# A hybrid decoder layer on one core: the stretch between output projection and up projection, with the next weight tile rounded in two halves, half of the mean of squares summed on TensorE, and the last residual group split

## The chip, the cores and the metric

The kernel runs on one core of a Trainium2 chip. The metric is device microseconds for one execution of the whole layer, lower is better; the time given is the median of the runs.

## The reference

One inference step of one decoder layer for 256 prompt tokens and 64 sample tokens (T = 320 columns), model width 2048, all in float32. What touches the change is the residual step after the mixer and the first product of the feed-forward part:

```python
mixed = (jax.nn.sigmoid(ga) * (o_a @ w_a) + jax.nn.sigmoid(gb) * (o_hg @ w_b)) @ w_o
x1 = x + rmsnorm(mixed, ln2)
ffn, new_conv = conv_ffn(rmsnorm(x1, ln3), conv_buf, w_up, cw, cb, w_dn)
y = x1 + rmsnorm(ffn, ln4)
```

`rmsnorm(x, w)` is `x * rsqrt(mean(x * x) + 1e-6) * w` over the 2048 features. `conv_ffn` multiplies by `w_up` (2048 x 11264), runs a causal convolution of width 3, a gated GELU and the product with `w_down`.

## The kernel before, in words

Activations lie feature-major: 16 tiles of 128 features (index `k`, `KT` = 16), each 128 partitions x 320 tokens. Every large product is made of three TensorE matmuls in a rounded format: operand and weight are each split in a high part (`hH`, `whi`) and a low part (`hL`, `wlo`), and `gemm` issues `whi*hH`, `whi*hL`, `wlo*hH` for each of 16 feature tiles, 48 matmuls for one weight tile of 2048 x 128. SyncE loads a weight tile into one of two `raw` slots, ScalarE copies it to `whi` in two halves of 8 feature tiles (`split` in the scalar block, L632 and L634), VectorE subtracts to get `wlo`, also in two halves (L1106), and TensorE waits for each half (`lo_ready`). Weight tiles are numbered through the program; `N_OUT` and `N_FFN` are the first ones of the output and of the up projection. A split of tile n+2 waits until the gemm of tile n is done (`used`), since it goes into the same slot.

The order of every engine's work is written out by hand. Between the last gemm of the output projection and steady up projection it is this:

- ScalarE squares and scales the last output tile (L982, L983), runs a dummy square root that brings its table in (L991), takes the square root of the token means (L993), copies the convolution history (L996), makes `whi` of tile N_FFN+1 (`split_after(N_OUT + KT - 1)`), and then for each k writes `hH` (L1002) and the square `xsq` (L1003) of the new residual.
- VectorE finishes the statistics (`root_tokens`), clears `sqs` (L1509), then goes through `RES_GROUPS`: for each group of feature tiles it scales `y1` by the root that TensorE spread over the partitions in PSUM bank 2 (L1518), makes the low parts `hL` of the group before (`h_low`, L1505), waits for itself and adds to `x1` (L1523). Before the group that begins at tile 4 it makes `wlo` of tile N_FFN+1. `arrived(k)` tells ScalarE how many groups must be there for tile k. Behind the loop come the tree of sums over the 16 tiles of `xsq` (`square_sum`, L1494: 8, 4, 2, 1 tiles wide) with the `wlo` of the next two weight tiles between, then `root_rows`, which makes the reciprocal for the second norm (`rsu`, L1499 and L1501); ScalarE takes its root (L1018). The first use of `rsu` is L1553, where the first up-projected tile is scaled.
- TensorE transposes the history, spreads the root (`root_rows`), and then runs the first two up tiles side by side: feature tile k of weight tile N_FFN as soon as `hL` of k is there, and feature tile k-6 (`LAG`) of weight tile N_FFN+1 beside it. `IDLE` adds `keep_busy` products, matmuls of constants into bank 7, after k = 1, 3, 7 and 11. Then it runs 12 feature tiles of weight tile N_FFN+2, the product of a matrix of 1/2048 with the summed squares, the other 4, and waits for `mean_v` (the reciprocal) before tile N_FFN+3. From tile N_FFN+4 on a loop (`turn`) takes over; its `wlo` comes behind the whole first convolution on VectorE.

Of the kernel before, what the change touches and what calls it, by code (L numbers as in the profile page):

```python
# [25 lines left out]
KT = D // P  # L26
# [89 lines left out]
def turns(eng, times, turn, count=None):  # L116


    start = count.n if count else 0
    turn(0)  # L120
    per = count.n - start if count else 0
    if times == 2:
        turn(1)
        return
    with eng.Fori(1, times) as j:
        if count:
            count.n = j * per + start
        turn(j)
    if count:
        count.n = start + times * per  # L130
# [7 lines left out]
def layer(nc, a, o, xt_dram, gate_dram):  # L138
# [163 lines left out]
    def c_(name):  # L302
        return cst[:, CP[name]]
# [58 lines left out]
        S(n) for n in ("y_fin", "yt_ps", "yt_ok", "nc_ps", "nc_ok", "y_out", "copy_out"))  # L362

    RES_GROUPS = ((0, 1), (1, 2), (2, 4), (4, 8), (8, 12), (12, 16))

    def arrived(k):

        return 1 + sum(k >= k1 for _, k1 in RES_GROUPS)

    def up_bank(i, s):  # L370

# [11 lines left out]
    with nc.Block() as block:  # L383
# [240 lines left out]
        def _(act):  # L624
            A = Count(act, ac_c)

            def split(n, half, slot):

                act.wait_ge(loaded[slot][0], half * 16 + 16)
                if not isinstance(n, int) or n >= 2:  # L630
                    act.wait_ge(used, n - 1)
                act.activation(whi[:, slot, 0:8], raw[:, slot, 0:8], ACT.Copy).then_inc(hi_ready, 1)  # L632
                act.wait_ge(loaded[slot][1], half * 16 + 16)
                act.activation(whi[:, slot, 8:16], raw[:, slot, 8:16], ACT.Copy).then_inc(hi_ready, 1)  # L634

            def split_after(n, i=None, per=0):

                if n + 2 < N_ALL:
                    m = n + 2
                    if i is None:  # L640
                        split(m, m // 2, m % 2)
                    else:
                        split(i * per + m, i * (per // 2) + m // 2, m % 2)
# [342 lines left out]
                        split_after(N_OUT + u, j, 2)  # L986

            turns(act, KT // 2 - 1, turn)
            turn(KT // 2 - 1)

            act.activation(stat[:, 7:8], stat[:, 7:8], ACT.Sqrt)  # L991
            act.wait_ge(mean_v, 1)
            act.activation(stat[:, 3:6], stat[:, 3:6], ACT.Sqrt).then_inc(rstd_ok, 1)  # L993
            for i in range(4):
                act.wait_ge(hist_ps, i + 1)
                act.activation(hist[:, :, 4 * i:4 * i + 4],  # L996
                               ps[:, 3 + i, 0:4 * 2 * FT].rearrange("p (b f) -> p f b", b=4), ACT.Copy
                               ).then_inc(hist_ok, 1)
            split_after(N_OUT + KT - 1)
            for k in range(KT):  # L1000
                act.wait_ge(x_new, arrived(k))
                act.activation(hH[:, k, :], x1[:, k, :], ACT.Copy, scale=ln[:, 2, k:k + 1]).then_inc(h2h, 1)  # L1002
                act.activation(xsq[:, k, :], x1[:, k, :], ACT.Square).then_inc(x_sq, 1)  # L1003

# [92 lines left out]
        def _(dve):  # L1097
            V = Count(dve, dv_c)
            TT, TS, STT = dve.tensor_tensor, dve.tensor_scalar, dve.scalar_tensor_tensor

            def split(n, slot):

                for w in range(2):
                    rows = slice(8 * w, 8 * w + 8)
                    dve.wait_ge(hi_ready, n * 2 + (w + 1))
                    TT(wlo[:, slot, rows], raw[:, slot, rows], whi[:, slot, rows].bitcast(F32), ALU.subtract  # L1106
                       ).then_inc(lo_ready, 1)

            def split_after(n, i=None, per=0):
                if n + 2 < N_ALL:  # L1110
                    split(n + 2 if i is None else i * per + (n + 2), n % 2)
# [377 lines left out]
            def square_sum(half):  # L1489

                dve.wait_ge(x_sq, KT)
                if half < 8:
                    dve.wait_ge(x_add, {4: 1, 2: 2, 1: 3}[half])
                TT(xsq[:, 0:half, :], xsq[:, 0:half, :], xsq[:, half:2 * half, :], ALU.add).then_inc(x_add, 1)  # L1494

            def root_rows():

# [8 lines left out]
                    ).then_inc(h2l, 1)  # L1506

            root_tokens(1)
            V.add(dve.memset(sqs[:], 0.0))  # L1509
            dve.wait_ge(free[0], R_FFN // 2)  # L1510
            dve.wait_ge(free[1], R_FFN // 2)
            dve.wait_ge(x1_in, 64)
            dve.wait_ge(root_ps, 1)
            done = 0
            for k0, k1 in RES_GROUPS:
                if k0 == 4:
                    split_after(N_OUT + KT - 1)
                V.add(TT(y1[:, k0:k1, :], y1[:, k0:k1, :], ps[:, 2:3, 0:T].to_broadcast([P, k1 - k0, T]), ALU.mult))  # L1518
                for k in range(done, k0):
                    h_low(k)  # L1520
                done = k0
                V.sync()
                TT(x1[:, k0:k1, :], x1[:, k0:k1, :], y1[:, k0:k1, :], ALU.add).then_inc(x_new, 1)  # L1523
# [3 lines left out]
            dve.wait_ge(hist_ok, 4)  # L1527
            dve.wait_ge(h2l, KT)
            V.add(dve.memset(ue[:, :, :, 0:2], 0.0))
            V.sync()  # L1530
            n0, r0, i0 = N_FFN, R_FFN, 0
            for part, cnt in enumerate(PARTS):
                def turn(j):
                    for par in range(2):
# [5 lines left out]
                        for s in range(2):  # L1540
                            col = i + s * FT
                            if not later(i) and s == 0:
                                square_sum(8)
                                split_after(n0)
                                square_sum(4)
                                square_sum(2)
                                square_sum(1)
                                split_after(n0 + 1)
                                root_rows()
                                dve.wait_ge(rstd_ok, 2)  # L1550
                            dve.wait_ge(used, j * 4 + (n0 + 2 * par + s + 1))
                            bank = up_bank(i, s)
                            V.add(TT(ue[:, par, s, 2:2 + SEQ], ps[:, bank, 0:SEQ], rsu[:, 0:SEQ], ALU.mult))  # L1553
                            TT(ue[:, par, s, 2 + SEQ:UW].rearrange("p (b c) -> p b c", b=DB)[:, :, 2:],
                               ps[:, bank, SEQ:T].rearrange("p (b c) -> p b c", b=DB),
                               rsu[:, SEQ:T].rearrange("p (b c) -> p b c", b=DB), ALU.mult).then_inc(free[s], 1)
                            if later(i):
                                if not final(j, par, s):
                                    split_after(n0 + 2 * par + s, j, 4)
                            dve.wait_ge(u_ev, i * 2 + (s + 1))  # L1560
                            V.add(STT(cc[:, s, :], ue[:, par, s, 1:UW - 1], conv[:, 1, ds(col, 1)], cc[:, s, :],
                                      ALU.mult, ALU.add))
                            V.sync()
                            STT(cc[:, s, :], ue[:, par, s, 2:UW], conv[:, 2, ds(col, 1)], cc[:, s, :],
                                ALU.mult, ALU.add).then_inc(c_ok, 1)
                            V.add(dve.tensor_copy(newc[:, ds(col, 1), :].rearrange("p o (b c) -> p (o b) c", b=NSEQ),
                                                  ue[:, par, s, UW - 90:UW].rearrange("p (b c) -> p b c", b=NSEQ)[:, :, 8:]))
# [62 lines left out]
        def _(pe):  # L1630
# [449 lines left out]
                        gemm(j * 2 + (N_OUT + u), (N_OUT + u) % 2, ps[:, u, 0:T], mH, mL, all16)  # L2080

            turns(pe, KT // 2, turn)
            def keep_busy(times, bank=0):

                for i in range(times):
                    product(ps[:, bank, 0:T], c_("mean_d"), cst[:, 0:T])

            def mean_tokens():

# [27 lines left out]
            for part, cnt in enumerate(PARTS):  # L2117
# [6 lines left out]
                    gemm(n0 + s, (n0 + s) % 2, ps[:, s, 0:T], hH, hL, all16[k0:k1], done=(k1 == KT),  # L2124
                         start=(k0 == 0), stop=(k1 == KT))

                IDLE = {1: 1, 3: 5, 7: 2, 11: 2}
                if part == 0:
                    for s in range(2):
                        pe.wait_ge(free[s], r0 // 2)  # L2130
                    for k in range(KT):
                        pe.wait_ge(h2l, k + 1)
                        first(k, k + 1, 0)
                        if k >= LAG:
                            first(k - LAG, k - LAG + 1, 1)
                        if k in IDLE:
                            keep_busy(IDLE[k], 7)
                    first(KT - LAG, KT, 1)
                    pe.wait_ge(hist_ok, 4)
                    gemm(n0 + 2, n0 % 2, ps[:, up_bank(1, 0), 0:T], hH, hL, all16[:12], done=False, stop=False)  # L2140
                    pe.wait_ge(x_add, 4)
                    product(ps[:, 7, 0:T], c_("mean_d"), xsq[:, 0, :]).then_inc(mean_ps, 1)
                    gemm(n0 + 2, n0 % 2, ps[:, up_bank(1, 0), 0:T], hH, hL, all16[12:], start=False)
                    pe.wait_ge(mean_v, 2)
                    gemm(n0 + 3, (n0 + 1) % 2, ps[:, up_bank(1, 1), 0:T], hH, hL, all16)
                    with pe.Fori(2, cnt) as i:
                        turn(i)
                else:
                    turns(pe, cnt, turn)
# [124 lines left out]
```

## Time and profile before

| | us |
|---|---|
| median of 3 runs | 2031.95 |
| lowest and highest run | 2031.69, 2032.03 |
| span of the profiled execution, first to last instruction | 2027.7 |
| median of the runs less that span | 4.25 |
| TensorE matmuls busy in the span | 1978.6 (98%) |
| VectorE busy | 1101.8 (54%) |
| ScalarE busy | 841.0 (41%) |

The profile gives the profiled execution's span and no device time of its own, so the line with 4.25 stands for what lies around it. Times in the profile are microseconds from the span's start. Busy TensorE time counts matmuls that overlap, so a full share says that it never ran dry and not that it ran at its best. The stretch of the change lies between 1042 and 1095 us. Each row of a timeline is a start, a duration from first start to last end, the engine, the line, the operation with its output and inputs, the count of merged instructions, and in brackets how long the engine sat idle before it and what it then waited for.

### The profile page before, as it was taken

To read this page: it belongs to the slowest core of one execution; us is meant where nothing else is said; L and a number is where in the kernel's file an instruction comes from. 1 tells how busy PE (TensorE), PEld (TensorE's weight loads), DVE (VectorE), ACT (ScalarE), POOL (GpSimd) and SP (SyncE) were. 2 spreads that over 40 slices of the span, in tenths; PEclk is the share of its full clock that TensorE was granted. 3 is DMA by queue.
4 is the path that set the end of the run, shared out by engine and by line. 5 is a ranking of instruction groups with operands and counts; after the bars stand their busy time and mean duration, and the time that the engine had idled before them with its cause. 6 is when DMAs were issued, how large, how long until landed. Compare 5 with 4: busy or idle time off the path is not lost.

```text
span 2027.7 us, 36353 instructions
## 1 busy us (share of the span) xinstructions
PE 1978.6 (98%) x13585; PEld 1935.2 (95%) x13585; DVE 1101.8 (54%) x1963; ACT 841.0 (41%) x1346; POOL 120.8 (6%) x186
## 2 busy tenths in 40 slices
PE   7999999988999999999989999999999999999997
PEld 6999999988999999999989999999999999999996
DVE  5322563323666765654357666534666644566655
ACT  6332564334344443543354444323444433344443
POOL 2710101110000000110000000000000000000001
PEclk8999999999999999999999999999999999999997
DMA  7997646776554654776754555555555555555452
GB/s 229 236 272 187 161 110 167 192 222 168 133 151 129 166 145 129 203 192 170 190 132 118 152 145 145 151 153 152 145 145 151 152 153 145 146 151 153 125 157 82
DMA packets 545996, 324.71 MB, mean 160 GB/s; under 512 B 12753, under 2 KB 535426, under 8 KB 545272
## 3 DMA queue, kind: packets, MB, share of 16 engines
q1 hardware_dynamic: 520976, 272.14, 50.3%
q0 software_dynamic: 11200, 41.29, 7.0%
q10 hardware_dynamic: 13736, 10.14, 1.7%
q8 instruction: 55, 0.90, 0.2%
q14 instruction: 29, 0.24, 0.0%
HBM read 305.01 MB, written 22.04 MB: 161 GB/s over the span
## 4 chain that ended last, share of the span: by engine, by line
PE 91%; DVE 3%; DMA 2%; ACT 2%; issue 1%; SPq 0%; ACTq 0%; POOL 0%; DVEq 0%; POOLq 0%
PE ps L1641 82%; PE ps L1632 7%; DMA raw<-in_w_in 1%; DVE wlo L1106 1%; PE ps L2193 1%; DMA xtok<-in_x_prompt 1%; PE ps L1854 0%; ACT hH L1002 0%; ACT hf L675 0%; DVE xsq L1494 0%; PE ps L1800 0%; DVE x L1523 0%; ACT whi L632 0%; DMA sg<-merge_gates 0%; DVE hf L1136 0%
## 5 line engine op out<-in xcount | busy, mean ns | idle before, releaser
L1641 PE MATMUL ps<-hH,whi 128*128 128x320 f32 x2752 | 869.6, 316 | 14.1 <-DVE hL L1505 5.1
L1106 DVE TENSOR_TENSOR wlo<-raw,whi 128x1024 fp32r<-128x1024 f32 x504 | 595.1, 1222 | 509.3 <-ACT whi L632 490.9
L1641 PE MATMUL ps<-hH,wlo 128*128 128x320 f32 x2752 | 852.0, 310 | 0.0
L1641 PE MATMUL ps<-hL,whi 128*128 128x320 f32 x2752 | 851.7, 309 | 0.0
L1641 PEld LDWEIGHTS ps<-hH,whi 128*128 128x128 f32 x2752 | 518.7, 188 | 27.7 <-issue 13.0
L632 ACT ACTIVATE whi<-raw 128x1024 fp32r<-128x1024 f32 x253 | 268.0, 1059 | 621.6 <-PE ps L1641 601.3
L1641 PEld LDWEIGHTS ps<-hL,whi 128*128 128x128 f32 x2752 | 518.9, 189 | 1.0
L1641 PEld LDWEIGHTS ps<-hH,wlo 128*128 128x128 f32 x2752 | 518.2, 188 | 0.0
L634 ACT ACTIVATE whi<-raw 128x1024 fp32r<-128x1024 f32 x253 | 264.4, 1045 | 18.9 <-DMA raw<-in_w_in 18.7
L1641 PE MATMUL ps<-aH,whi 128*128 128x320 f32 x704 | 218.1, 310 | 1.1 <-DVE wlo L1106 1.1
L1641 PE MATMUL ps<-aH,wlo 128*128 128x320 f32 x704 | 217.5, 309 | 0.0
L1641 PE MATMUL ps<-aL,whi 128*128 128x320 f32 x704 | 217.5, 309 | 0.0
L1641 PEld LDWEIGHTS ps<-aH,whi 128*128 128x128 f32 x704 | 132.2, 188 | 1.5 <-issue 1.3
L1641 PEld LDWEIGHTS ps<-aL,whi 128*128 128x128 f32 x704 | 132.2, 188 | 0.0
L1641 PEld LDWEIGHTS ps<-aH,wlo 128*128 128x128 f32 x704 | 132.2, 188 | 0.0
L1553 DVE TENSOR_TENSOR ue<-ps,rsu 128x256 f32<-128x256 f32 x88 | 37.3, 423 | 104.7 <-PE ps L1641 103.2
L1641 PE MATMUL ps<-oH,whi 128*128 128x320 f32 x256 | 79.3, 310 | 0.6 <-DVE wlo L1106 0.6
L1641 PE MATMUL ps<-oL,whi 128*128 128x320 f32 x256 | 79.1, 309 | 0.0
L1641 PE MATMUL ps<-oH,wlo 128*128 128x320 f32 x256 | 79.1, 309 | 0.0
L1641 PE MATMUL ps<-mH,whi 128*128 128x320 f32 x256 | 79.1, 309 | 0.0
L1641 PE MATMUL ps<-mL,whi 128*128 128x320 f32 x256 | 79.1, 309 | 0.0
L1641 PE MATMUL ps<-mH,wlo 128*128 128x320 f32 x256 | 79.1, 309 | 0.0
(301 smaller groups left out, 1793.9 us busy)
## 6 DMA issues: line engine op xcount, KB each, us to landing
raw<-in_w_up SPq DMA_DIRECT2D x176, 512.0 KB, 4.7
raw<-in_w_in SPq DMA_DIRECT2D x170, 512.0 KB, 5.0
raw<-in_w_down SPq DMA_DIRECT2D x80, 512.0 KB, 4.6
raw<-in_w_out SPq DMA_DIRECT2D x32, 512.0 KB, 4.6
w_buf<-in_cmp_w SPq DMA_DIRECT2D x32, 256.0 KB, 5.3
raw<-in_w_branch_a SPq DMA_DIRECT2D x16, 512.0 KB, 4.5
raw<-in_w_branch_b SPq DMA_DIRECT2D x16, 512.0 KB, 5.1
merge_gates<-mgate ACTq DMA_DIRECT2D x32, 160.0 KB, 2.1
```

What stands on the lines that cost most here:

```text
L632: act.activation(whi[:, slot, 0:8], raw[:, slot, 0:8], ACT.Copy).then_inc(hi_ready, 1)
L634: act.activation(whi[:, slot, 8:16], raw[:, slot, 8:16], ACT.Copy).then_inc(hi_ready, 1)
L1106: TT(wlo[:, slot, rows], raw[:, slot, rows], whi[:, slot, rows].bitcast(F32), ALU.subtract).then_inc(lo_ready, 1)
L1553: V.add(TT(ue[:, par, s, 2:2 + SEQ], ps[:, bank, 0:SEQ], rsu[:, 0:SEQ], ALU.mult))
L1632: return pe.matmul(out, lhsT, rhs, start=start, stop=stop, skip_group_check=True)
L1641: ins = pe.matmul(out, ww[:, slot, w, :], xx[:, k, :], start=(start and q == 0 and p_ == 0), stop=(stop and q == last and p_ == 2), skip_g ...
L2193: ins = pe.transpose(ps[0:m, 3 + k % 4, i * P:i * P + P], acc[:, k, i * P:i * P + m], ident)
```

## The change

It does six things, all between the two projections.

1. The dummy square root of ScalarE moves ahead of the last turn of the output projection.
2. Weight tile N_FFN+1 is rounded in halves at other places: on ScalarE the first half ahead of the wait for the token statistics, the second right behind the square root; on VectorE the first half behind `root_tokens` and the second ahead of the group that begins at tile 2.
3. The clearing of `sqs` moves behind the residual loop.
4. The last residual group of four tiles becomes two of two (`SUM_GROUPS`).
5. TensorE adds the squares of tiles 0 to 7 into bank 7, one product for each, in place of the `keep_busy` products after k = 1, 3, 7 and 11. VectorE's tree covers tiles 8 to 15 alone (widths 4, 2, 1), and the last product adds its result.
6. That last product comes after 9 feature tiles of weight tile N_FFN+2 (12 before), and the wait for `mean_v` before tile N_FFN+3 is gone.

```diff
     RES_GROUPS = ((0, 1), (1, 2), (2, 4), (4, 8), (8, 12), (12, 16))
+    SUM_GROUPS = ((0, 1), (1, 2), (2, 4), (4, 8), (8, 12), (12, 14), (14, 16))
...
             turns(act, KT // 2 - 1, turn)
+            act.activation(stat[:, 7:8], stat[:, 7:8], ACT.Sqrt)
             turn(KT // 2 - 1)
 
-            act.activation(stat[:, 7:8], stat[:, 7:8], ACT.Sqrt)
+            split(N_FFN + 1, (N_FFN + 1) // 2, (N_FFN + 1) % 2, (0,))
             act.wait_ge(mean_v, 1)
             act.activation(stat[:, 3:6], stat[:, 3:6], ACT.Sqrt).then_inc(rstd_ok, 1)
+            split(N_FFN + 1, (N_FFN + 1) // 2, (N_FFN + 1) % 2, (1,))
             for i in range(4):
                 act.wait_ge(hist_ps, i + 1)
...
-            split_after(N_OUT + KT - 1)
             for k in range(KT):
-                act.wait_ge(x_new, arrived(k))
+                act.wait_ge(x_new, arrived(k, SUM_GROUPS))
...
             def square_sum(half):
 
                 dve.wait_ge(x_sq, KT)
-                if half < 8:
-                    dve.wait_ge(x_add, {4: 1, 2: 2, 1: 3}[half])
-                TT(xsq[:, 0:half, :], xsq[:, 0:half, :], xsq[:, half:2 * half, :], ALU.add).then_inc(x_add, 1)
+                if half < 4:
+                    dve.wait_ge(x_add, {2: 1, 1: 2}[half])
+                at = KT // 2
+                TT(xsq[:, at:at + half, :], xsq[:, at:at + half, :], xsq[:, at + half:at + 2 * half, :], ALU.add
+                   ).then_inc(x_add, 1)
...
             root_tokens(1)
-            V.add(dve.memset(sqs[:], 0.0))
+            split(N_FFN + 1, (N_FFN + 1) % 2, (0,))
...
-            for k0, k1 in RES_GROUPS:
-                if k0 == 4:
-                    split_after(N_OUT + KT - 1)
+            for k0, k1 in SUM_GROUPS:
+                if k0 == 2:
+                    split(N_FFN + 1, (N_FFN + 1) % 2, (1,))
...
             V.add(dve.memset(ue[:, :, :, 0:2], 0.0))
+            V.add(dve.memset(sqs[:], 0.0))
...
-                                square_sum(8)
+                                square_sum(4)
                                 split_after(n0)
-                                square_sum(4)
                                 square_sum(2)
                                 square_sum(1)
                                 split_after(n0 + 1)
...
-                IDLE = {1: 1, 3: 5, 7: 2, 11: 2}
...
-                        if k in IDLE:
-                            keep_busy(IDLE[k], 7)
+                        if k < KT // 2:
+                            pe.wait_ge(x_sq, k + 1)
+                            product(ps[:, 7, 0:T], c_("mean_d"), xsq[:, k, :], start=(k == 0), stop=False)
                     first(KT - LAG, KT, 1)
                     pe.wait_ge(hist_ok, 4)
-                    gemm(n0 + 2, n0 % 2, ps[:, up_bank(1, 0), 0:T], hH, hL, all16[:12], done=False, stop=False)
-                    pe.wait_ge(x_add, 4)
-                    product(ps[:, 7, 0:T], c_("mean_d"), xsq[:, 0, :]).then_inc(mean_ps, 1)
-                    gemm(n0 + 2, n0 % 2, ps[:, up_bank(1, 0), 0:T], hH, hL, all16[12:], start=False)
-                    pe.wait_ge(mean_v, 2)
+                    gemm(n0 + 2, n0 % 2, ps[:, up_bank(1, 0), 0:T], hH, hL, all16[:9], done=False, stop=False)
+                    pe.wait_ge(x_add, 3)
+                    product(ps[:, 7, 0:T], c_("mean_d"), xsq[:, KT // 2, :], start=False).then_inc(mean_ps, 1)
+                    gemm(n0 + 2, n0 % 2, ps[:, up_bank(1, 0), 0:T], hH, hL, all16[9:], start=False)
```

VectorE, from the reciprocal of the token statistics to the scaling of the first group of four; L numbers of the kernel before:

```order
L1487 RECIPROCAL stat<-stat 128x3
L1509 MEMSET sqs 128x320
L1518 TENSOR_TENSOR y_137<-y_137,ps 128x320
L1523 TENSOR_TENSOR x_142<-x_142,y_137 128x320
L1518 TENSOR_TENSOR y_137<-y_137,ps 128x320
L1505 SCALAR_TENSOR_TENSOR hL<-x_142,prm,hH 128x320
L1523 TENSOR_TENSOR x_142<-x_142,y_137 128x320
L1518 TENSOR_TENSOR y_137<-y_137,ps 128x640
L1505 SCALAR_TENSOR_TENSOR hL<-x_142,prm,hH 128x320
L1523 TENSOR_TENSOR x_142<-x_142,y_137 128x640
L1106 TENSOR_TENSOR wlo<-raw,whi 128x1024 x2
L1518 TENSOR_TENSOR y_137<-y_137,ps 128x1280
```

The same place in the changed kernel:

```order
L1489 RECIPROCAL stat<-stat 128x3
L1108 TENSOR_TENSOR wlo<-raw,whi 128x1024
L1522 TENSOR_TENSOR y_137<-y_137,ps 128x320
L1527 TENSOR_TENSOR x_142<-x_142,y_137 128x320
L1522 TENSOR_TENSOR y_137<-y_137,ps 128x320
L1509 SCALAR_TENSOR_TENSOR hL<-x_142,prm,hH 128x320
L1527 TENSOR_TENSOR x_142<-x_142,y_137 128x320
L1108 TENSOR_TENSOR wlo<-raw,whi 128x1024
L1522 TENSOR_TENSOR y_137<-y_137,ps 128x640
L1509 SCALAR_TENSOR_TENSOR hL<-x_142,prm,hH 128x320
L1527 TENSOR_TENSOR x_142<-x_142,y_137 128x640
L1522 TENSOR_TENSOR y_137<-y_137,ps 128x1280
```

One half of `wlo` took the place of the clearing of `sqs`, and the other stands one group earlier, ahead of the group of two.

VectorE, from the last group of the residual to the end of the tree of squares, before:

```order
L1518 TENSOR_TENSOR y_137<-y_137,ps 128x1280
L1505 SCALAR_TENSOR_TENSOR hL<-x_142,prm,hH 128x320 x4
L1523 TENSOR_TENSOR x_142<-x_142,y_137 128x1280
L1505 SCALAR_TENSOR_TENSOR hL<-x_142,prm,hH 128x320 x4
L1529 MEMSET ue 128x4x2
L1537 COPY ue<-hist 128x8x2 x2
L1494 TENSOR_TENSOR xsq<-xsq 128x2560
L1106 TENSOR_TENSOR wlo<-raw,whi 128x1024 x2
L1494 TENSOR_TENSOR xsq<-xsq 128x1280
L1494 TENSOR_TENSOR xsq<-xsq 128x640
L1494 TENSOR_TENSOR xsq<-xsq 128x320
```

And in the changed kernel, from the second scaling of the split group on:

```order
L1522 TENSOR_TENSOR y_137<-y_137,ps 128x640
L1509 SCALAR_TENSOR_TENSOR hL<-x_142,prm,hH 128x320 x2
L1527 TENSOR_TENSOR x_142<-x_142,y_137 128x640
L1509 SCALAR_TENSOR_TENSOR hL<-x_142,prm,hH 128x320 x2
L1533 MEMSET ue 128x4x2
L1534 MEMSET sqs 128x320
L1542 COPY ue<-hist 128x8x2 x2
L1497 TENSOR_TENSOR xsq<-xsq 128x1280
L1108 TENSOR_TENSOR wlo<-raw,whi 128x1024 x2
L1497 TENSOR_TENSOR xsq<-xsq 128x640
L1497 TENSOR_TENSOR xsq<-xsq 128x320
```

The last add of four tiles became two of two with low parts between them, the clearing of `sqs` came in, and the add of eight tiles is gone.

TensorE at the first two feature tiles of the up projection, before:

```order
L1632 MATMUL ps<-cst 128x320 x4
L1641 MATMUL ps<-hH,whi 128x320
L1641 MATMUL ps<-hL,whi 128x320
L1641 MATMUL ps<-hH,wlo 128x320
L1641 MATMUL ps<-hH,whi 128x320
L1641 MATMUL ps<-hL,whi 128x320
L1641 MATMUL ps<-hH,wlo 128x320
L1632 MATMUL ps<-cst 128x320
```

And in the changed kernel:

```order
L1636 MATMUL ps<-cst 128x320 x4
L1645 MATMUL ps<-hH,whi 128x320
L1645 MATMUL ps<-hL,whi 128x320
L1645 MATMUL ps<-hH,wlo 128x320
L1636 MATMUL ps<-xsq,cst 128x320
L1645 MATMUL ps<-hH,whi 128x320
L1645 MATMUL ps<-hL,whi 128x320
L1645 MATMUL ps<-hH,wlo 128x320
L1636 MATMUL ps<-xsq,cst 128x320
```

A product with `xsq` now stands behind every feature tile up to k = 7; the products of constants alone are gone from there on.

## Rows read from the trace of the kernel before

**Rows 1.** Timeline of TensorE, 1056 to 1095 us.

```profile
1056.05 0.41 PE L1641 MATMUL ps<-hH,whi 128*128 128x320 f32 x1 [3.63 <-DVE hL L1505]
...
1057.60 3.93 PE L1632 MATMUL ps<-cst 128*128 128x320 f32 x10
1061.12 0.55 PE L1641 MATMUL ps<-hH,whi 128*128 128x320 f32 x1
...
1076.04 0.39 PE L1641 MATMUL ps<-hH,whi 128*128 128x320 f32 x1
...
1081.39 0.70 PE L1632 MATMUL ps<-xsq,cst 128*128 128x320 f32 x2
...
1084.87 0.42 PE L1641 MATMUL ps<-hH,whi 128*128 128x320 f32 x1 [1.02 <-DVE rsu L1501]
...
1094.41 0.42 PE L1641 MATMUL ps<-hH,whi 128*128 128x320 f32 x1 [2.24 <-DVE wlo L1106]
```

**Rows 2.** Busy time by windows: PE, PEld, DVE, ACT, POOL, clock as share, DMA, GB/s.

```profile
1057.00:1058.00 1.00, 1.00 (x4) 0.93 (x4) 1.00 (x2) 0.10 (x1) 0.00 (x0) 0.50 1.09 320
...
1060.00:1061.00 1.00, 1.00 (x5) 0.75 (x4) 0.74 (x3) 1.00 (x4) 0.00 (x0) 1.00 0.00 0
```

**Rows 3.** Timeline of VectorE, 1044 to 1062 us.

```profile
1044.78 0.18 DVE L1487 RECIPROCAL stat<-stat 128x3 f32<-128x3 f32 x1
...
1046.83 0.49 DVE L1518 TENSOR_TENSOR y<-y,ps 128x320 f32<-128x320 f32 x1 [1.54 <-PE ps L1632]
...
1048.98 0.55 DVE L1505 SCALAR_TENSOR_TENSOR hL<-x,prm,hH 128x320 fp32r<-128x320 f32 x1 [0.73 <-ACT hH L1002]
...
1051.04 0.82 DVE L1523 TENSOR_TENSOR x<-x,y 128x640 f32<-128x640 f32 x1
1051.78 2.35 DVE L1106 TENSOR_TENSOR wlo<-raw,whi 128x1024 fp32r<-128x1024 f32 x2
1054.05 1.48 DVE L1518 TENSOR_TENSOR y<-y,ps 128x1280 f32<-128x1280 f32 x1
...
1061.40 1.49 DVE L1523 TENSOR_TENSOR x<-x,y 128x1280 f32<-128x1280 f32 x1
```

**Rows 4.** Timeline of ScalarE, 1043 to 1069 us.

```profile
1043.00 0.52 ACT L983 ACTIVATE y<-ps,prm 128x320 f32<-128x320 f32 x1
1043.54 1.28 ACT L991 ACT_TABLE_LOAD   x1
...
1044.99 0.21 ACT L993 ACTIVATE stat<-stat 128x3 f32<-128x3 f32 x1
1045.10 1.51 ACT L996 ACTIVATE hist<-ps 128x352 f32<-128x352 f32 x4
1046.47 1.08 ACT L632 ACTIVATE whi<-raw 128x1024 fp32r<-128x1024 f32 x1
...
1048.37 0.58 ACT L1002 ACTIVATE hH<-x,prm 128x320 fp32r<-128x320 f32 x1
...
1067.95 0.56 ACT L1002 ACTIVATE hH<-x,prm 128x320 fp32r<-128x320 f32 x1 [1.67 <-DVE x L1523]
...
1068.78 0.55 ACT L1002 ACTIVATE hH<-x,prm 128x320 fp32r<-128x320 f32 x1
```

**Rows 5.** Timeline of VectorE, 1066 to 1086 us.

```profile
1066.43 1.49 DVE L1523 TENSOR_TENSOR x<-x,y 128x1280 f32<-128x1280 f32 x1
...
1070.99 0.55 DVE L1505 SCALAR_TENSOR_TENSOR hL<-x,prm,hH 128x320 fp32r<-128x320 f32 x1 [0.26 <-ACT hH L1002]
...
1071.94 2.82 DVE L1494 TENSOR_TENSOR xsq<-xsq 128x2560 f32<-128x2560 f32 x1
...
1076.95 3.01 DVE L1494 TENSOR_TENSOR xsq<-xsq 128x1280 f32<-128x1280 f32 x3
...
1082.14 0.48 DVE L1499 TENSOR_SCALAR rsu<-ps 128x320 f32<-128x320 f32 x1
...
1085.35 0.42 DVE L1553 TENSOR_TENSOR ue<-ps,rsu 128x256 f32<-128x256 f32 x1 [0.54 <-ACT rsu L1018]
```

More of the change, by code:

```diff
@@ L364, in layer, with arrived @@
     RES_GROUPS = ((0, 1), (1, 2), (2, 4), (4, 8), (8, 12), (12, 16))
-    def arrived(k):
-        return 1 + sum(k >= k1 for _, k1 in RES_GROUPS)
+    SUM_GROUPS = ((0, 1), (1, 2), (2, 4), (4, 8), (8, 12), (12, 14), (14, 16))
+    def arrived(k, groups=RES_GROUPS):
+        return 1 + sum(k >= k1 for _, k1 in groups)
     def up_bank(i, s):
@@ L625, in _, with split @@
             A = Count(act, ac_c)
[L627 to L634, printed above, removed]
+            def split(n, half, slot, parts=(0, 1)):
+                for w in parts:
+                    act.wait_ge(loaded[slot][w], half * 16 + 16)
+                    if w == 0 and (not isinstance(n, int) or n >= 2):
+                        act.wait_ge(used, n - 1)
+                    act.activation(whi[:, slot, 8 * w:8 * w + 8], raw[:, slot, 8 * w:8 * w + 8], ACT.Copy
+                                   ).then_inc(hi_ready, 1)
             def split_after(n, i=None, per=0):
@@ L1099, in _, with split @@
             TT, TS, STT = dve.tensor_tensor, dve.tensor_scalar, dve.scalar_tensor_tensor
-            def split(n, slot):
-                for w in range(2):
+            def split(n, slot, parts=(0, 1)):
+                for w in parts:
                     rows = slice(8 * w, 8 * w + 8)
@@ L2082, in _, with keep_busy @@
             turns(pe, KT // 2, turn)
-            def keep_busy(times, bank=0):
+            def keep_busy(times):
                 for i in range(times):
-                    product(ps[:, bank, 0:T], c_("mean_d"), cst[:, 0:T])
+                    product(ps[:, 0, 0:T], c_("mean_d"), cst[:, 0:T])
             def mean_tokens():
```

## The prediction

> **What bounds the kernel now.** I read the timeline of TensorE first, since that engine is busy for 98% of the span and every microsecond it stands still is paid at the end. In the stretch of the change it stands still three times that matter: 3.63 us for the low part of the third feature tile, 1.02 us for the reciprocal of the second norm, and 2.24 us for the low part of weight tile N_FFN+4 [rows 1]. From 1061.12 to 1081.39 it has no such gap. So it is not one engine that bounds this place but a chain which changes engine: VectorE and ScalarE up to the low parts, TensorE through the two side-by-side up tiles and 12 feature tiles of the third, and from the product of the squares (1081.39) on VectorE and ScalarE again: reciprocal, root, first convolution, and only then the `wlo` that TensorE waits for at 1094.41. The last wait is the one that ends late. The convolution chain has one input from this stretch, `rsu`. The 9.06 us from its first use at 1085.35 [rows 5] to TensorE's start at 1094.41 [rows 1] are a chain of dependent steps that the change does not touch. What the change is worth is therefore how much earlier `rsu` comes; behind 1094.41 TensorE is fed without a gap of this size, so that is kept to the end.
>
> The views in order: TensorE's timeline for the gaps, the windows for its clock, then VectorE's and ScalarE's timelines for who is late at each step. All times below are the last digits of 10xx in the profiled execution; the sum is made against its span of 2027.7 us and taken off the median 2031.95, on the assumption that the 4.25 us around the span stay.
>
> **The change part by part.**
>
> *Where the clock stood.* TensorE's granted clock was at half, the 1.2 GHz level, between 1057 and 1058, and full again by 1060 to 1061 [rows 2]. It fell behind the 3.63 us of standing still that end at 1056.05, and rose while TensorE worked without a pause, on the matmuls from 1056.05 and on ten records of constants (five `keep_busy` products) that took 3.93 us [rows 1].
>
> *The first half of `wlo` (gain 0 by itself, 1.13 where it is taken away).* VectorE is idle for 1.54 us ahead of the first scaling at 46.83, which waits for TensorE's root, and clears `sqs` in the time before [rows 3]. Two halves of `wlo` cost 2.27 us of VectorE's time (51.78 to the next start at 54.05), so one costs 1.13 [rows 3]. Put behind the reciprocal (44.78 + 0.18) it runs from 44.97 to 46.19 and ends 0.6 us before 46.83: hidden. If TensorE's root came earlier the cover would shrink, but TensorE's part ahead of it is not changed. ScalarE can deliver: the table load of 1.28 us moves away from 43.54 into the time when ScalarE waits for the last output tile, so `whi` starts at about 43.41 and is done by 44.5, ahead of the root at 44.99, which waits for VectorE's reciprocal and is not delayed [rows 4]. Moving the load gains nothing directly for that reason: the reciprocal ended at 44.96, when the load was just over.
>
> *ScalarE's first `hH` (gain 0.49).* Before, ScalarE made both `whi` halves behind the history, and the first `hH` started at 48.37 although the first group had been added at 47.85 [rows 3, 4]. Now one half lies before the root, the second runs from about 45.10 to 46.16, and the four history copies (1.51 us) end near 47.6. `hH` starts at 47.88. VectorE's first low part, which waited 0.73 us for it at 48.98, starts at 48.49.
>
> *The second half* still costs 1.13 in VectorE's row, now one group earlier. With 0.49 from `hH` and 1.13 from the half that moved, everything on VectorE from the group at tile 4 on comes 1.62 us earlier: the add at 61.40 [rows 3] goes to 59.78.
>
> *The split group (loss 0.45).* ScalarE needs 0.83 us for each k (67.95, 68.78) [rows 4] and is the slower one. From the add at 59.78: `hH` of tile 11 starts 3.98 later as before, its `hL` at 64.34, the next add starts at 64.81 and takes 0.82 like the other two-tile add [rows 3], so `hH` of tile 12 starts at 65.66 and of 13 at 66.49. `hL` of 13 starts at 67.07, the last add at 67.54, `hH` of tile 14 at 68.39, and `hL` of tiles 14 and 15 at 68.97 and 69.80. Unsplit, the last `hL` would come 1.62 before 70.99 [rows 5], at 69.37. So tiles 12 and 13 come earlier and 14 and 15 later, and the last low part is 0.43 later than it need be.
>
> *TensorE through the two up tiles (gain 1.9).* 36 matmuls of the third tile took from 76.04 to 81.39, so 0.147 each, six 0.88 [rows 1]. A low part is visible to TensorE 0.80 after its start (0.55 and 0.25 for the first matmul). In the changed kernel tile 4 starts at 58.3; from there to tile 11 it has 7.9 us of work with the four products of squares (0.41 each, as the ten constant records of 3.93 at partly half clock bound from above), and it arrives at tile 14 near 68.8. It waits for `hL` of tile 14 until 69.77, does 14, 15 and the 18 lagging matmuls, and is through at 74.2. Before it started the next weight tile at 76.04. Its `wlo` must be there: half the tree (a four-tile add of 1.5 us from 71.0, where an eight-tile add took 2.82 [rows 5]) ends at 72.5, so the first half is ready at 73.7. Covered by 0.5. The products replace `keep_busy` work and add nothing; the eight lie in waits or ahead of tile 14, where 0.9 us of slack is left.
>
> *The last product after 9 tiles (gain 1.34).* 27 matmuls take 4.0, so it starts at 78.2 instead of 81.39: 3.2 us earlier in all. The tree must be ready: its last two adds end at 76.1. VectorE must be free: the second `wlo` ends at 78.4, and the product's result comes at 78.9. `rsu` is therefore started at 78.95 instead of 82.14 [rows 5], **3.2 us earlier**. If TensorE were even earlier, VectorE would bound this at 78.4, a gain of 3.75.
>
> *The wait for `mean_v`.* Its 1.02 us [rows 1] are given back at once: TensorE runs tile N_FFN+3 from 81.8 to 88.9 and then waits for `wlo` of N_FFN+4 until 91.2, some 2.3 us as before. Value nothing. *Clearing `sqs`* later costs 0.33 in front of the half tree, inside the cover of 0.5.
>
> Sum: 0.49 + 1.13 − 0.45 for the last low part; 0.7 more at the end of the up tiles (1.84 there, since before TensorE came to tiles 14 and 15 behind a backlog and then waited for the `wlo` that ended at about 76); 1.34 for the earlier product. That is 3.2 us, and 2031.95 − 3.2 = **2028.8**.
>
> *A rule against it.* In the rows above the clock fell when TensorE had stood still and rose only under work. The Trainium skill, TensorE: Matmul & The Clock Gate, Part 1, says that "the default state is throttled, and activity releases the throttle", so that sparse work would not bring the clock back. The trace agrees in so far as it shows one fall and one rise.
>
> **The rivals.**
>
> *Clock low all through (slower).* The change takes away the constants behind k = 1 and 3 and puts one short product behind each k, with 1.7 to 2.4 us of waiting between groups up to 58.3. At half clock a matmul takes at most twice as long. The slack at tile 14 (0.9 us) and the gain (3.2) are used up when the low level lasts some 8 us beyond 58.3. If it lasts to the end of the up tiles, the 14 us of work become at most 28 and end at 86.3 instead of 74.2; with the 3.2 gained elsewhere that is 9 us behind the kernel before, **2041** at worst, and half of that for half the stretch. For it: fewer fillers. Against it: the longest standstill shrinks from 3.63 to about 2.4 us, and before, the low level ended during work as dense as what follows 58.3. The skill's sentence above, taken alone, speaks for this rival.
>
> *TensorE late at the end of the up tiles (smaller gain).* One low stretch as long as the one seen (some 3.4 us) that falls on 68 to 74 costs 1.7 us of which nothing is hidden: gain 1.5, **2030.4**. It would also come about if the products with `xsq` break the flow of the rounded matmuls by more than the constants did.
>
> *VectorE bounds, TensorE early.* If TensorE's wait at tile 14 is shorter than worked out, or the split group costs nothing, the gain goes to the bound of 3.75, **2028.2**. Over 4.06 us it would have to shorten VectorE's own chain too.
>
> *The edit does not do it.* If the first scaling at 46.83 is delayed by the half `wlo` (cover 0.6), or `raw` of the tile is not there for ScalarE's early half, the 1.13 is lost and the first half of the chain keeps its length; with the later product alone the gain is about **2.0**, 2030.0. No DMA is added, and the tile is loaded well before.
>
> **How the numbers follow.** 0.2% is 4.06 us, about what a measurement of this kernel can tell from no change. Forecast 0.70 (2028.3 to 2029.3), VectorE bounds 0.12, smaller gains by the clock or by a lost cover 0.14, clock low throughout 0.04. The range from 2028.0 to 2030.1 takes in the bound by VectorE on one side and most of the smaller gains on the other. Faster by over 0.2% needs more than 4.06 us where I find a bound at 3.75: 0.08. Slower by over 0.2% is the first rival: 0.03. Within 0.2%: 0.89.
>
> **What would show it.** Right: `hL` of the first tile near 48.5; the add of tiles 8 to 11 at 59.8; the last `hL` near 69.8; the last product near 78.2; the reciprocal right behind; no gap for `rsu` on TensorE but one of about 2.3 us for `wlo` near 91. Wrong: a half clock behind 60; VectorE waiting for ScalarE's `whi`; a gap on TensorE before tile N_FFN+2; a last gap much shorter than 2.2 us with an unchanged end.

## The result, and the profile after

| | us |
|---|---|
| changed kernel, median of 20 runs (lowest, highest) | 2028.15 (2024.74, 2031.42) |
| kernel before beside it, median of 20 runs (lowest, highest) | 2031.36 (2028.54, 2035.53) |
| ratio, with its 95% interval | 0.9982 [0.9976, 0.9989] |
| span of the profiled execution of the changed kernel | 2026.9 |

The two medians lie 3.21 us apart. The ratio, taken over all runs, stands for 3.7 us less, its interval for 2.2 to 4.9. The interval does not reach 1, so the change is faster, by a little under 0.2%.

One execution differs from the next by several microseconds, so the two profiles are compared over two pieces, each between two marks. The **way** runs from the start of ScalarE's last square of the output projection (`sq<-ps`, 1042.66 in the kernel before) to TensorE's first matmul of weight tile N_FFN+4; the **rest** runs from there to the end of the span. Before, the way is 1094.41 − 1042.66 = 51.75 us and the rest 933.29. After, the marks are 1045.26 and 1093.62: way **48.36**, rest 933.28. The way is 3.39 shorter and the rest is the same. The profiled execution of the changed kernel came to the first mark 2.60 us later; this is why the spans differ by 0.8 only. Of the change, only the moved table load lies ahead of that mark, and a second profile of the changed kernel reached it at 1042.89, so these 2.60 us differ from execution to execution.

VectorE's timeline of the changed kernel, from the token statistics to the first scaled tile, has these rows; subtract 2.60 to hold them against [rows 3, 5]:

```profile
1047.38 0.18 DVE L1489 RECIPROCAL stat<-stat 128x3 f32<-128x3 f32 x1
1047.47 1.19 DVE L1108 TENSOR_TENSOR wlo<-raw,whi 128x1024 fp32r<-128x1024 f32 x1
1049.43 0.49 DVE L1522 TENSOR_TENSOR y<-y,ps 128x320 f32<-128x320 f32 x1 [0.77 <-PE ps L1636]
...
1051.07 0.55 DVE L1509 SCALAR_TENSOR_TENSOR hL<-x,prm,hH 128x320 fp32r<-128x320 f32 x1 [0.23 <-ACT hH L1004]
...
1062.35 1.49 DVE L1527 TENSOR_TENSOR x<-x,y 128x1280 f32<-128x1280 f32 x1
...
1072.36 0.55 DVE L1509 SCALAR_TENSOR_TENSOR hL<-x,prm,hH 128x320 fp32r<-128x320 f32 x1 [0.26 <-ACT hH L1004]
...
1073.67 1.48 DVE L1497 TENSOR_TENSOR xsq<-xsq 128x1280 f32<-128x1280 f32 x1
1075.07 2.35 DVE L1108 TENSOR_TENSOR wlo<-raw,whi 128x1024 fp32r<-128x1024 f32 x2
1077.34 1.42 DVE L1497 TENSOR_TENSOR xsq<-xsq 128x640 f32<-128x640 f32 x2
1078.67 2.35 DVE L1108 TENSOR_TENSOR wlo<-raw,whi 128x1024 fp32r<-128x1024 f32 x2
1081.35 0.49 DVE L1503 TENSOR_SCALAR rsu<-ps 128x320 f32<-128x320 f32 x1 [0.33 <-PE ps L1636]
...
1084.57 0.42 DVE L1557 TENSOR_TENSOR ue<-ps,rsu 128x256 f32<-128x256 f32 x1 [0.54 <-ACT rsu L1020]
```

The half `wlo` lies in the idle time ahead of the first scaling, which still waits for TensorE. The wait of VectorE for the first `hH` fell from 0.73 us to 0.23. The reciprocal's first step waits 0.33 us for TensorE, so TensorE bounds it and VectorE is close behind.

TensorE's timeline of the changed kernel at its waits and products:

```profile
1054.41 0.42 PE L1645 MATMUL ps<-hH,whi 128*128 128x320 f32 x1 [1.30 <-DVE hL L1509]
...
1057.01 0.42 PE L1645 MATMUL ps<-hH,whi 128*128 128x320 f32 x1 [1.34 <-DVE hL L1509]
...
1060.73 0.41 PE L1645 MATMUL ps<-hH,whi 128*128 128x320 f32 x1 [1.50 <-DVE hL L1509]
...
1072.16 0.41 PE L1645 MATMUL ps<-hH,whi 128*128 128x320 f32 x1 [0.69 <-DVE hL L1509]
...
1080.62 0.70 PE L1636 MATMUL ps<-xsq,cst 128*128 128x320 f32 x2
...
1093.62 0.41 PE L1645 MATMUL ps<-hH,whi 128*128 128x320 f32 x1 [2.19 <-DVE wlo L1108]
```

The wait of 3.63 us of [rows 1] became short ones, and the wait of 1.02 us for `rsu` is gone. The last one is there as before, 2.19 us for `wlo` of tile N_FFN+4, and it stands at the end of the shortened chain.

### The profile page after: what moved, and what is told of

It is laid out like the page before. It is cut to its first block, busy times and chain, and to the rows that moved or that the text cites. A ratio compares the mean times of both kernels' runs of the same rounds, so it can differ in the third digit from the quotient of the medians.

```text
span 2026.9 us, 36344 instructions
## 1 busy us (share of the span) xinstructions
PE 1977.0 (98%) x13581; PEld 1934.3 (95%) x13581; DVE 1098.7 (54%) x1964; ACT 841.5 (42%) x1346; POOL 120.8 (6%) x186
## 4 chain that ended last, share of the span: by engine, by line
PE 92%; DVE 3%; DMA 2%; ACT 2%; issue 1%; POOL 0%; ACTq 0%; SPq 0%; POOLq 0%; DVEq 0%
PE ps L1645 83%; PE ps L1636 7%; DMA raw<-in_w_in 1%; DVE wlo L1108 1%; PE ps L2196 1%; DMA xtok<-in_x_prompt 0%; PE ps L1858 0%; DMA sg<-merge_gates 0%; ACT whi L634 0%; ACT hH L1004 0%; DVE x L1527 0%; ACT hf L676 0%; PE ps L1804 0%; DVE hf L1138 0%; DVE hL L1509 0%
## 5 line engine op out<-in xcount | busy, mean ns | idle before, releaser
L634 ACT ACTIVATE whi<-raw 128x1024 fp32r<-128x1024 f32 x506 | 508.4, 1052 | 644.1 <-PE ps L1645 604.3
L1028 ACT ACTIVATE cc<-ue,prm 128x336 f32<-128x336 f32 x88 | 57.7, 655 | 18.5 <-issue 15.9
```

The costliest lines, as they stand in the source:

```text
L634: act.activation(whi[:, slot, 8 * w:8 * w + 8], raw[:, slot, 8 * w:8 * w + 8], ACT.Copy).then_inc(hi_ready, 1)
L1028: act.activation(cc[:, s, :], ue[:, par, s, 0:UW - 2], ACT.Identity, scale=conv[:, 0, ds(col, 1)], bias=conv[:, 3, ds(col, 1)]).then_inc(u ...
```

## The experiments

All are read by way and rest, each from one profiled execution. A way repeats closely: the changed kernel, profiled again below, gave 48.38 where it had given 48.36.

**The last group unsplit.** Edit, on the changed kernel:

```diff
-    SUM_GROUPS = ((0, 1), (1, 2), (2, 4), (4, 8), (8, 12), (12, 14), (14, 16))
+    SUM_GROUPS = ((0, 1), (1, 2), (2, 4), (4, 8), (8, 12), (12, 16))
```

> The changed kernel with the last residual group of four tiles again. Measured is the way from the start of ScalarE's last square of the output projection to TensorE's first matmul of weight tile N_FFN+4: 51.75 us before, 48.36 changed. My walk says that the split costs 0.43 us on the last low part and 0.28 at the end of the two up tiles, where VectorE has 0.33 us of idle time to give: 48.1. Rival (the split helps, as tiles 12 and 13 come earlier): 48.6 or more.

Way 48.07. The last `hL` started 26.68 us behind the last square, where it had been 27.10: 0.42 earlier. The split costs 0.29 us; it does not help.

**The last product after 12 tiles.** `all16[:9]` and `all16[9:]` become `all16[:12]` and `all16[12:]`.

> The changed kernel with the last product after 12 feature tiles of weight tile N_FFN+2, as before, and still no wait for the reciprocal. If TensorE's place in line bounds the mean, nine matmuls at 0.147 us come back: 48.36 + 1.32 = 49.7. If VectorE's tree and rounding bound it, 48.4 to 48.9.

Way 49.70, 1.34 more: nine matmuls at about 0.15 us each, so TensorE's place in line set the mean. But the rest took 935.94, 2.66 more than in the changed kernel. The windows around TensorE's first matmul of tile N_FFN+4 (1092.86 in this run), columns as in [rows 2], show a low clock there:

```profile
1091.00:1095.00 4.00, 2.14 (x8) 2.14 (x9) 3.96 (x10) 3.88 (x5) 0.00 (x0) 0.60 0.19 53
1095.00:1099.00 4.00, 4.00 (x18) 4.00 (x17) 3.96 (x9) 0.71 (x2) 0.00 (x0) 0.55 0.83 238
```

TensorE is busy all through the second window and starts 18 matmuls in it, at a granted clock of 0.55. In the changed kernel, the same kind of window holds 29 at 1.00:

```profile
1095.00:1099.00 4.00, 4.00 (x29) 4.00 (x28) 3.96 (x8) 1.32 (x2) 0.00 (x0) 1.00 0.89 260
```

The gap ahead of it had grown from 2.19 to 3.51 us. I come back to this below.

The clock was also low early in this run, for 6.8 us around these windows:

```profile
1054.00:1061.00 7.00, 6.09 (x17) 4.75 (x18) 6.74 (x10) 4.12 (x10) 0.00 (x0) 0.52 0.08 25
```

This used up nearly all the slack at tile 14: TensorE stood still there for about 0.1 us, where it was 0.69 in the changed kernel. It did not lengthen the way, as a later run with the same order up to that point and the clock full throughout shows (filler in the last gap, 49.70 too).

**The rounding where it was.** Both halves of tile N_FFN+1 again behind the history on ScalarE and ahead of the group at tile 4 on VectorE:

```diff
-            split(N_FFN + 1, (N_FFN + 1) // 2, (N_FFN + 1) % 2, (0,))
...
-            split(N_FFN + 1, (N_FFN + 1) // 2, (N_FFN + 1) % 2, (1,))
...
+            split_after(N_OUT + KT - 1)
             for k in range(KT):
...
-            split(N_FFN + 1, (N_FFN + 1) % 2, (0,))
...
-                if k0 == 2:
-                    split(N_FFN + 1, (N_FFN + 1) % 2, (1,))
+                if k0 == 4:
+                    split_after(N_OUT + KT - 1)
```

> The changed kernel with weight tile N_FFN+1 rounded where it was: on ScalarE behind the history, on VectorE both halves ahead of the group at tile 4. First low part 0.48 us later, add of tiles 8 to 11 1.62 later, and since TensorE waits for tile 14 all of it arrives: 48.36 + 1.6 = 50.0. Rival (TensorE has slack behind tile 8 that takes it up): under 49.2.

Way 50.04, 1.68 us more than in the changed kernel. This is the price of the two halves together with ScalarE's later first `hH`. The first low part waited for ScalarE again, and both halves stand in the row of the chain, as VectorE's timeline of this run shows:

```profile
1051.07 0.55 DVE L1508 SCALAR_TENSOR_TENSOR hL<-x,prm,hH 128x320 fp32r<-128x320 f32 x1 [0.74 <-ACT hH L1003]
...
1053.87 2.35 DVE L1107 TENSOR_TENSOR wlo<-raw,whi 128x1024 fp32r<-128x1024 f32 x2
```

**The whole tree on VectorE.** `square_sum(8)` and `(4)` back, the products of constants in place of those with squares, product after 9 tiles:

```diff
-                        if k < KT // 2:
-                            pe.wait_ge(x_sq, k + 1)
-                            product(ps[:, 7, 0:T], c_("mean_d"), xsq[:, k, :], start=(k == 0), stop=False)
+                        for _ in range({1: 1, 3: 5, 7: 2, 11: 2}.get(k, 0)):
+                            product(ps[:, 7, 0:T], c_("mean_d"), cst[:, 0:T])
...
-                                square_sum(4)
+                                square_sum(8)
                                 split_after(n0)
+                                square_sum(4)
...
-                    pe.wait_ge(x_add, 3)
-                    product(ps[:, 7, 0:T], c_("mean_d"), xsq[:, KT // 2, :], start=False).then_inc(mean_ps, 1)
+                    pe.wait_ge(x_add, 4)
+                    product(ps[:, 7, 0:T], c_("mean_d"), xsq[:, 0, :]).then_inc(mean_ps, 1)
```

> The changed kernel with the whole tree of squares on VectorE again (8, 4, 2, 1 tiles wide) and the products of constants after k = 1, 3, 7 and 11 in place of the products with squares; the last product stays after 9 feature tiles. The rounding of the next tile comes 1.4 us later and the tree's end 2.8, so VectorE bounds: 48.36 + 2.6 = 51.0. In my forecast this part stood as cover, not as a term; if the reciprocal is bound by TensorE alone, it is 48.4 to 49.4.

Way 50.88: this part is worth 2.52 us as long as the others are there. VectorE has no idle time left ahead of `rsu`:

```profile
1072.10 2.82 DVE L1497 TENSOR_TENSOR xsq<-xsq 128x2560 f32<-128x2560 f32 x1
1074.83 2.35 DVE L1108 TENSOR_TENSOR wlo<-raw,whi 128x1024 fp32r<-128x1024 f32 x2
1077.10 3.01 DVE L1497 TENSOR_TENSOR xsq<-xsq 128x1280 f32<-128x1280 f32 x3
1080.03 2.35 DVE L1108 TENSOR_TENSOR wlo<-raw,whi 128x1024 fp32r<-128x1024 f32 x2
1082.30 0.48 DVE L1503 TENSOR_SCALAR rsu<-ps 128x320 f32<-128x320 f32 x1
```

**The same without any filler.** The `for _ in range(...)` lines above are left out too.

> As the run with the full tree on VectorE, but also without the products of constants after k = 1, 3, 7 and 11, so that TensorE has the least work between the first low parts. If TensorE's clock falls there, it falls ahead of tile 14 where TensorE has slack, and the way to tile N_FFN+4 stays what it was with the products, 50.9 us. Rival (clock low all through): the low level lasts past the two stretches of 3.4 us seen so far and the way is over 52.5.

Way 50.90. TensorE's clock was low for 10.2 us, the longest stretch of all runs, and the way did not feel it. The windows of this run:

```profile
1053.00:1064.00 11.00, 7.14 (x25) 6.34 (x26) 10.74 (x14) 6.12 (x15) 0.00 (x0) 0.53 0.16 48
1064.00:1067.00 3.00, 3.00 (x22) 3.00 (x22) 2.23 (x5) 2.33 (x6) 0.00 (x0) 1.00 0.00 0
```

The clock was full again before tile 14, where TensorE waited 0.70 us for `hL`, so that stretch could not lengthen the way. This kernel gives TensorE less to do than the changed one, and VectorE bounds its mean, so it does not settle the rival of a low clock all through by itself. The run with 12 tiles adds that 6.8 us of low clock in the changed kernel's own order cost nothing either. The two leave that rival without support: in no profile did the low level last to the end of the up tiles.

That less filler made the low stretch longer is not shown. In the changed kernel's order up to tile 14 it lasted 0, 0, 0, 0, 3.4 and 6.8 us in six profiles (the kernel itself twice, and four edits that lie behind that place). One order can thus differ by 6.8 us from execution to execution, and with and without filler differ by only 3.4 (6.8 and 10.2, one profile each). The quoted sentence of the Trainium skill, TensorE: Matmul & The Clock Gate, Part 1, makes activity what releases the throttle. The profiles agree in so far as each low stretch ended while TensorE was at work.

**12 tiles with the wait put back.** As with 12 tiles, and `pe.wait_ge(mean_v, 2)` ahead of tile N_FFN+3.

> The changed kernel with the last product after 12 feature tiles and the wait for the reciprocal put back ahead of tile N_FFN+3. Way to tile N_FFN+4: 49.7 us, as with the 12 tiles alone, since that wait is off the chain. But the standstill of 3.5 us ahead of tile N_FFN+4 should become one of about 1.3 and one of about 2.2, and if the half clock seen behind 3.5 us of standing still comes from its length, the rest of the program takes 933.3 us again and not 935.9.

Way 49.69: the wait costs nothing, as forecast. The standstill did become two, 1.01 and 2.24 us, but the clock fell all the same, for 3.4 us, and the rest took 934.08. That is 0.8 more than in the changed kernel, where it had been 2.7, and the expected 933.3 was missed. So the clock fell behind a standstill of 2.2 us too.

**Half of the next rounding behind the first scaled tile.** With the unsplit group and the product after 6 tiles:

```diff
-                                split_after(n0 + 1)
+                                split(N_FFN + 3, (N_FFN + 3) % 2, (0,))
                                 root_rows()
...
+                            elif s == 0:
+                                split(N_FFN + 3, (N_FFN + 3) % 2, (1,))
                             dve.wait_ge(u_ev, i * 2 + (s + 1))
```

> The changed kernel with the last group unsplit, the last product after 6 feature tiles, and VectorE's second half of the rounding of tile N_FFN+3 moved from ahead of the reciprocal to behind the first scaled tile, where VectorE waits 0.8 us for ScalarE. If VectorE's own chain is the bound that is left, the reciprocal starts 1.3 us earlier than with the unsplit group alone, the half costs 0.35 of it, and the way to tile N_FFN+4 is 47.1 us, 4.6 less than before. Rival (TensorE needs that half earlier, or bounds the mean): 48.0 or more.

Way 47.01, ratio to the kernel before 0.9964 [0.9951, 0.9978]. `rsu` starts 1.31 us earlier than with the unsplit group alone, and the half costs 0.25 us behind it. VectorE's timeline of this run, where the half fills its wait for ScalarE:

```profile
1075.62 1.22 DVE L1108 TENSOR_TENSOR wlo<-raw,whi 128x1024 fp32r<-128x1024 f32 x1
1077.11 0.49 DVE L1503 TENSOR_SCALAR rsu<-ps 128x320 f32<-128x320 f32 x1 [0.27 <-PE ps L1638]
...
1080.81 1.22 DVE L1108 TENSOR_TENSOR wlo<-raw,whi 128x1024 fp32r<-128x1024 f32 x1
1081.94 0.56 DVE L1567 SCALAR_TENSOR_TENSOR cc<-ue,prm,cc 128x336 f32<-128x336 f32 x1
```

**The changed kernel once more.**

> The changed kernel itself once more. Way to tile N_FFN+4 48.4 us in its profile; against the kernel before 3.4 us less, a ratio of 0.9983. Behind tile N_FFN+4 the rest takes 933.3 us when the clock stays full, about 1 us more when it falls there.

Way 48.38, rest 932.93, ratio 0.9986 [0.9977, 0.9995].

**The halves alone, on the kernel before.**

> The kernel before with the rounding of tile N_FFN+1 in halves, the early table load and the late clearing of sqs, and nothing else of the change. Last low part 1.62 us earlier than before (26.7 after the last square). In the kernel before VectorE ended its second rounding at the very moment at which the mean came, so its row bounds as well: its eight-tile add moves by 1.62 less 0.33 for clearing sqs, and the way to tile N_FFN+4 is 51.75 - 1.3 = 50.45 us. If TensorE alone bounds, 50.1. Rival (without the other parts nothing of it arrives): 51.3 or more.

Way 50.84, a gain of 0.91 where 1.3 was expected. The last `hL` did come 1.66 earlier (26.67 behind the last square). What the expectation missed is TensorE: it had no marked wait from 1054.25 until the one of 1.01 us for `rsu` that ended at 1083.80, with the `keep_busy` products in its row, ScalarE's next `whi` waited 2.73 us for it, and VectorE 0.18 us for the mean. Its clock was at half for 6.8 us of that stretch, against 3.4 us in the kernel before, so part of what is missing may be this execution's clock. How much stays open.

**The product after 5 tiles** instead of 6, on the kernel of way 47.01.

> The kernel with the second half of the rounding behind the first scaled tile (way 47.01 us), with the last product after 5 feature tiles of weight tile N_FFN+2 instead of 6. VectorE stood still for 0.27 us for TensorE's mean; three matmuls are 0.44, so VectorE bounds and the way is 46.75 us. If the tree of squares is not ready by then, TensorE waits for it and the way stays above 46.9.

Way 46.63, ratio 0.9969 [0.9957, 0.9980], not to be told from the one before by time, 0.38 better by way. It is the shortest way of all and 5.12 us less than before. VectorE has no wait left ahead of `rsu`, as expected.

**Filler in the last gap.** Twelve tiles again, and behind tile N_FFN+3:

```diff
                     gemm(n0 + 3, (n0 + 1) % 2, ps[:, up_bank(1, 1), 0:T], hH, hL, all16)
+                    pe.wait_ge(mean_v, 2)
+                    for _ in range(6):
+                        product(ps[:, 7, 0:T], c_("mean_d"), cst[:, 0:T])
```

> The changed kernel with the last product after 12 feature tiles, which left TensorE standing still for 3.5 us ahead of tile N_FFN+4 and at half clock behind it (rest of the program 935.9 us). Now six products of constants stand behind tile N_FFN+3, some 2.5 us of work in that gap. If the standstill made the clock fall, it stays full, the way stays 49.7 us and the rest takes 933.3 us. If the fall has another cause, the rest is over 934.5 again.

Way 49.70, rest 932.72, TensorE stands still for 0.29 us ahead of tile N_FFN+4, and the windows that stood at 0.60 and 0.55 in the run without filler are at full clock:

```profile
1091.00:1095.00 4.00, 3.71 (x22) 3.10 (x21) 3.96 (x9) 3.30 (x4) 0.00 (x0) 1.00 0.31 84
1095.00:1099.00 4.00, 4.00 (x30) 4.00 (x29) 3.50 (x6) 1.15 (x2) 0.00 (x0) 1.00 0.89 245
```

With four products on the changed kernel itself:

> The changed kernel with four products of constants (1.66 us) in the 2.2 us ahead of tile N_FFN+4. Way 48.4 us, rest 933.3 us. In the runs with a standstill of 2.2 us there the half clock showed in some executions and not in others; with 0.5 us left it should not show. If it shows all the same, or the way grows by more than 0.2 us, the filler has no use.

Way 48.40, rest 932.9, clock full.

## Why the prediction was right or wrong

*The chain.* Right: `rsu` was the one input of the convolution chain, and from its first use to TensorE's start there were 9.05 us (84.57 to 93.62), 9.06 before. In every run the way followed the start of `rsu`: this stretch was 9.05 to 9.07 us in all but the two with the half rounding inside it, where it was 9.31.

*The terms.* First `hH` and the half `wlo`: the first low part was forecast at 48.49 and came at 48.47 (less 2.60), the add of tiles 8 to 11 at 59.75 against 59.78. The split group: the last `hL` at 69.76 against 69.80, and taking the split away gave back 0.42 on it and 0.29 on the way. The last product: 78.02 against 78.2, and three tiles are worth 1.34 (49.70 − 48.36). Together 3.39 against 3.2. The 0.2 comes from the step "a low part is visible to TensorE 0.80 after its start": at tile 14 it was 0.61 (1071.55 to 1072.16). The first matmul, from which the 0.80 was read, was the exception. At its later waits TensorE started 0.60 behind the low part, behind short waits and long ones, already in the kernel before: the 3.63 us of [rows 1] end 0.60 behind this row of VectorE's.

```profile
1055.45 1.01 DVE L1505 SCALAR_TENSOR_TENSOR hL<-x,prm,hH 128x320 fp32r<-128x320 f32 x2
```

Two more sizes were off without reaching the sum. TensorE's waits between the early groups were 1.30 to 1.50 us, where 1.7 to 2.4 had been forecast. And a product with squares was put at 0.41, where the last one took about 0.53 of TensorE's row: it starts at 1080.62, and of the matmuls behind it, otherwise 0.147 apart, the second starts at 1081.30. The slack at tile 14 took that up and was 0.69 instead of 0.9.

*The parts together.* The price of the rounding is 1.68 on top of the other parts and 0.91 alone, the second with the longer low clock said above. The parts taken away one at a time show the same without that doubt: 1.68, 2.52 and 1.34, less the 0.29 of the split, are 5.25, and all together give 3.39. (The moves of the table load and of the clearing were not taken away by themselves.) So they are not independent: leaving one out brings back a bound that hides the others.

*The cover.* The half tree stood in the sum as cover. It covers more than I said: without it 2.52 us are lost.

*The step that failed* is the one that turned 3.2 us into chances: "0.2% is 4.06 us, about what a measurement of this kernel can tell from no change", and with it 0.89 for a result inside that band. I had three runs within 0.34 us of each other, took the band as the resolution, and so called a gain just inside it no change. The result did lie inside the band, at 0.18%, but it was no such thing as no change. With 20 runs of each, the two kernels, each spread over about 7 us, are still told apart to 0.07% each way, and the interval [0.9976, 0.9989] excludes 1.

The three runs were no fair sample either: the kernel before has a median of 2031.36 over 20 runs, not 2031.95. These 0.59 us are nearly all by which the forecast in us was off (2028.8, measured 2028.15); the 3.2 us themselves met a difference of 3.21 between the medians. That the medians met it more closely than the 3.39 of the two profiles is luck, as 0.07% is 1.3 us. The 4.25 us around the span came from setting the median of other runs against one execution's span; runs listed with their own spans lie 1.5 us above them. The sum was a difference, so this did not reach it.

*The rivals.* A low clock all through: seen in no profile, and 6.8 us of it (12 tiles) and 10.2 us (no filler) left the way as it was. TensorE late at the end of the up tiles: not in the profiles of the changed kernel, and in its variants where the clock fell early (1057 to 1060 in the unsplit one) the slack at tile 14 took it up. With 6.8 us only about 0.1 us of that slack was left, so a longer stretch would have begun to cost. VectorE as bound at 3.75: not reached, but the gap to it was 0.33 us. The edit without effect: out, since the half `wlo` left 0.77 us of idle time ahead of the first scaling.

*What I did not weigh* is the gap ahead of tile N_FFN+4. I called its 2.3 us the same as before and left it there; the clock was at half behind it in some of the runs, at a price of its own.

## What to carry to other kernels

When a stretch is a chain that changes engine, walk it instruction by instruction and move work that nobody waits for into waits. Here half a rounding of 1.13 us in a wait for TensorE was hidden, in a wait for ScalarE it cost 0.25, and with both halves in the row again, and ScalarE's first `hH` behind them, the way grew by 1.68. Leaving one bound in place can hide what the other parts gain, so price the parts together. And hold the size of a forecast against the interval that the measurement will have, not against the spread of three runs.

## What the runs showed of the hardware that was not expected

TensorE's clock behind the gap ahead of tile N_FFN+4 went to its half level, 1.2 GHz, as follows. With a standstill of 3.5 us there it fell in 3 of 3 profiled executions, and the rest took 933.94, 935.14 and 935.94 us. With 2.2 us it fell in 3 of 7 (the rounding where it was, 12 tiles with the wait, the halves alone) and not in the kernel before, the changed one (twice) and the unsplit one; where it fell the rest took 934.10, 934.08 and 935.06 us. With 1.1 us or less, by an earlier `wlo` or by filler, it fell in 0 of 4.

Without a fall the rest lay between 932.65 and 933.29 in all eight runs, so those with a fall took at least 0.65 us longer and at most 3.3. The low stretch was 6.8 us long where the rest was 935.94, and 3.4 us in the other five, whose rests still differ by 1.2; what else is in that difference is not shown. That filler keeps the clock up is supported for the 3.5 us by one run with it against three without. For the 2.2 us one run with filler shows no fall, and 4 of 7 without showed none either, so that stays open. Whether this is why runs of one kernel differ is not shown.
